# The last GEMM of a decoder layer in seven block products, with the operand sums made on GpSimd

## The chip, the cores and the metric

The kernel runs on one core of one Trainium2 chip. Its engines are TensorE (PE, with its weight loads as PEld), VectorE (DVE), ScalarE (ACT), GpSimd (POOL) and SyncE (SP, which here only issues DMAs). Each has its own instruction stream, carried out in order; they wait for each other with semaphores alone. The metric is the device time of one execution in microseconds (us), lower is better.

## The reference, cut to what matters

The reference is one step of a hybrid decoder layer for 512 prompt tokens and 64 sample tokens (8 sequences of 8), so T = 576 columns in all. A convolution branch and a sparse attention branch come first; the change doesn't touch them. Then follows the gated MLP, D_MODEL 2048, D_FF 5632:

```python
u = jnp.dot(h2, lp['w_up'])                      # 576 x 11264
uc = _dwconv_valid(u_hist, lp['w_dw_f'], lp['b_dw_f'])   # 3 taps along time
gate, val = jnp.split(uc, 2, axis=-1)
y = x1 + gt2 * jnp.dot(jax.nn.silu(gate) * val, lp['w_down'])
```

All is float32. The matrices are multiplied with each operand split into a high part h (rounded to fp32r by ScalarE) and a low part l (the difference, by GpSimd or VectorE): three matmuls, h·h, h·l and l·h, stand for one.

## The kernel before, in words

All data is held transposed, 128 features on the partitions and the 576 tokens along the row, in two halves of TH = 288. A matmul has a 128x128 weight tile and 288 columns.

**The up stage** (`product`, lines 1994 to 2022) runs over NU = 42 iterations i. Iteration i makes the value and the gate rows of feature tile i+2 as a product of 2x2 blocks: K halves by token halves on one side, value/gate by K halves on the other. It does so by seven block products p = 0 to 6 in place of eight (a Winograd form of Strassen's scheme). A product has two halves h, each of four weight tiles and three matmuls on each: 12 matmuls of one half, 24 of one product, 168 of an iteration. Four 512 KB blocks of `w_up` come into the four slots of `raw` (`block`, 780 to 798). The weight sides of products 1, 3, 4 and 6 are sums of these blocks, made by VectorE (`add_forms`, 2584). For each half ScalarE rounds the weights into `whi` (`form_hi`, 1294) and then GpSimd (products 0, 2, 3, 5, 6: `POOL_LO`, loop 923 to 930) or VectorE (products 1 and 4: `lo`, 2607) makes `wlo`, both f32 from two SBUF operands. GpSimd takes a half in two instructions of 256 columns. `whi` and `wlo` hold four halves, so ScalarE starts a half only when TensorE has ended the half four before (line 1297); this paces all engines to TensorE.

VectorE runs, in the same order in each iteration, the low parts of product 1, the value rows of the last iteration, `add_forms` 3 and 2, a convolution (`conv3`), the low parts of product 4, `add_forms` 4, a convolution, sums out of PSUM (`late_sum`, `gate_rows`), `gate` (silu(gate)·value into `gout[f % 2]`), `add_forms` 1 of the next iteration and `value_rows`. SP stores each `gout` tile in DRAM (`g_out`, 800).

**The down stage** (`down`, 1968) is plain: 11 groups g of four feature tiles (GT = 4), each read back from DRAM as one 1152 KB piece (`g_in`, 805), split into `gH` by ScalarE (`g_hi`) and `gL` by VectorE (`g_lo`). Within a group, eight weight pieces of 512 KB (m = 0 to 7) give 16 output tiles of 128 features; an output tile takes 4 x 3 x 2 matmuls, and VectorE adds each result times the gate to the residual row in SBUF (`residual`, 2490). That makes 11 x 16 x 24 = 4224 matmuls. In the last group the finished rows are transposed by TensorE (`y_tr`, 2039), copied out by ScalarE (`y_rows`, 1313) and stored.

```python
d = 8 * g + m
pe.wait_ge(s_lo, W0 + 10 * NU + d + 1)
for nn in range(2):
    n = 2 * m + nn
    pe.wait_ge(s_dy, 16 * g + n + 1)
```

Of the kernel before, what the change touches and what calls it, by code (L numbers as in the profile page):

```python
# [5 lines left out]
F32 = mybir.dt.float32  # L6
# [9 lines left out]
NS = DB * DS  # L16
# [173 lines left out]
def layer_program(nc, x_prompt, x_sample, cache_k, cache_v, cache_kidx, state_conv, state_ffn, page_table,  # L190
# [7 lines left out]
    with ctx:  # L198
# [119 lines left out]
        g32 = [at(o_c, "g32a", [128, GT, T]), at(4 * TB, "g32b", [128, GT, T])]  # L318
        gH = [at(o_c + 4 * TB, "gHa", [128, GT, T], F32R), at(XB, "gHb", [128, GT, T], F32R)]
        gL = [at(0, "gLa", [128, GT, T], F32R), at(XB + 4 * TB, "gLb", [128, GT, T], F32R)]  # L320
        gout = [four[:, CV:CV + T], four[:, CV + T:CV + 2 * T]]
        x1_far = nc.dram_tensor("x1_far", [KT, 128, T], F32, kind="Internal").ap()
        g_far = nc.dram_tensor("g_far", [FT, 128, T], F32, kind="Internal").ap()
# [14 lines left out]
        wlB = at(o_b + 8192, "wlB", [128, 2, 1024], F32R)  # L338
        yst = [tmp[:, 0, 0:512], tmp[:, 1, 0:512], sq[:, 0, 0:512], sq[:, 1, 0:512]]
# [87 lines left out]
        s_x1i, s_gi = [After(s_x[3], 16), After(s_x[4], 16), After(s_x2[0], 256), After(s_x2[1], 256)], [After(s_c, 32), After(s_early, 64)]  # L427
# [27 lines left out]

        def raw_in(s, i):
            return s_raw[s], 16 * (RAW0[s] + i + 1)
# [85 lines left out]
        def _(sp):  # L543
# [236 lines left out]
            def block(i, s):  # L780
# [12 lines left out]
                if i < NU:  # L793
                    col = v * DFF + f * 128
                    src, width = rows(wup[h * 1024:h * 1024 + 1024, col:col + 128], 8), 128
                else:
                    src, width = rows(wdn[0:GT * 128, s * 256:s * 256 + 256], GT), 256
                sp.dma_start(raw[:, s, :].rearrange("p (k n) -> p k n", n=width), src).then_inc(s_raw[s], 16)

            def g_out(f):  # L800

                sp.wait_ge(s_gt, f + 1)
                sp.dma_start(g_far[f], gout[f % 2]).then_inc(s_go[f % 2].sem, 16)

            def g_in(g, free):

                for a in range(2):
                    sp.wait_ge(*s_go[a].at(16 * (2 * g + 2)))
                sp.wait_ge(*free)
                sp.dma_start(g32[g % 2][:, :, :], g_far[GT * g:GT * g + GT].rearrange("k p t -> p k t")).then_inc(s_gi[g % 2].sem, 16)  # L810

            def x1_in(a, free):

                sp.wait_ge(*free)
                sp.dma_start(x1T[:, 4 * a:4 * a + 4, :], x1_far[4 * a:4 * a + 4].rearrange("k p t -> p k t")).then_inc(s_x1i[a].sem, 16)
# [3 lines left out]
            g_out(0)  # L819
            for i in range(NU - 1):  # L820
                block(i + 1, 3)
                block(i + 1, 2)
                if i % 4 == 3:
                    rows_ready(i // 4)
                    ffn_out(i // 4, i // 4 % 2)
                block(i + 1, 0)
                block(i + 1, 1)
                g_out(i + 1)
            last = NU - 1
            g_in(0, product_done(last, 1))  # L830
            for s in (3, 2, 0, 1):
                block(NU, s)
            for a in range(4):
                x1_in(a, product_done(last, 4))
                if a == 0:
                    g_out(FT - 2)
            g_in(1, product_done(last, 3))
            for g in range(NG):
                for m in range(8):
                    d = 8 * g + m  # L840
                    if d >= 4:
                        sp.wait_ge(s_lo, W0 + 10 * NU + d - 3)
                        sp.dma_start(raw[:, d % 4, :].rearrange("p (k n) -> p k n", n=256),
                                     rows(wdn[g * GT * 128:g * GT * 128 + GT * 128, m * 256:m * 256 + 256], GT)).then_inc(s_raw[d % 4], 16)
                    if g == 0 and m == 6:
                        g_out(FT - 1)
# [1876 lines left out]
```

## Time and profile before

| what | value |
|---|---|
| median of 3 runs | 2958.98 us (2956.8 to 2962.22) |
| the profiled execution | 2958.14 us, its span 2956.5 us |
| granted TensorE clock, mean | 0.971 |
| busy: PE, DVE, ACT, POOL | 94%, 59%, 36%, 50% |
| up stage, from the first to the last matmul of line 2020 | 1419 to 2369 us |
| down stage, from the first to the last matmul of line 1982 | 2372 to 2946 us |

The profile covers one execution. Times in its views are us from the start of the span. A matmul's duration there is 0.3 us, but they are pipelined, and one starts each 0.13 us: what a stretch costs TensorE is read from the chain or from starts, not from durations. A row of the timeline that says x8 merges eight instructions of one kind that follow each other; its second number is from the start of the first to the end of the last.

### The profile page before, as it was taken

How to read it: one execution, taken by the hardware profiler on the slowest of the kernel's cores; microseconds unless marked ns; L12 is line 12 of the kernel's file. 1: busy time of each engine (PE TensorE's matmuls, PEld its weight loads, DVE VectorE, ACT ScalarE, POOL GpSimd, SP SyncE). 2: the span in 40 equal slices, each digit the busy share in tenths (PEclk: the TensorE clock that was granted, in tenths of full speed). 3: DMA queues.
4: the chain of work that ended last, by engine and by line, in shares of the span. 5: the costliest groups of instructions: out<-in, count | busy, mean ns of one | idle time of the engine just before them, and what ended most of it. 6: DMA issues, size and time to landing. Idle time of an engine off the chain costs nothing.

```text
span 2956.5 us, 52668 instructions
## 1 busy us (share of the span) xinstructions
PE 2778.2 (94%) x20368; PEld 2531.7 (86%) x20368; DVE 1739.9 (59%) x3011; ACT 1067.3 (36%) x1970; POOL 1489.3 (50%) x1894
## 2 busy tenths in 40 slices
PE   5798899999989888998999999999999999999999
PEld 2287488889974558997999999999999989999998
DVE  2224469999877643225767776777776744444342
ACT  2212423332114433215555555555555522121212
POOL 0044344443340054446677777777777744445453
PEclk8899999999999999998999999999999999999999
DMA  8832255562248783343234333333433452332323
GB/s 274 273 108 59 64 177 176 176 180 60 73 142 304 223 255 117 120 136 87 66 106 118 106 104 115 110 100 110 121 99 106 137 188 99 102 118 95 118 80 100
DMA packets 473921, 391.94 MB, mean 133 GB/s; under 512 B 29416, under 2 KB 402820, under 8 KB 473092
## 3 DMA queue, kind: packets, MB, share of 16 engines
q1 hardware_dynamic: 462914, 363.24, 40.1%
q0 software_dynamic: 8704, 19.27, 2.1%
q10 hardware_dynamic: 2075, 6.34, 0.7%
q8 instruction: 148, 2.42, 0.3%
q14 instruction: 80, 0.66, 0.1%
HBM read 363.85 MB, written 25.66 MB: 132 GB/s over the span
## 4 chain that ended last, share of the span: by engine, by line
PE 76%; DVE 12%; DMA 3%; POOL 3%; issue 3%; ACT 2%; ACTq 0%; SPq 0%; DVEq 0%; POOLq 0%
PE ps L2020 30%; PE ps L1432 17%; PE ps L1982 17%; PE ps L1466 3%; DMA raw<-in_w_ada 3%; DVE ye L2289 2%; DVE yb L2286 2%; POOL wlo L934 2%; DVE prod L2270 1%; DVE scP L2197 1%; PE ps L1844 1%; POOL wlo L929 1%; PE ps L1598 1%; POOL wlo L880 1%; PE ps L1891 1%
## 5 line engine op out<-in xcount | busy, mean ns | idle before, releaser
L929 POOL TENSOR_TENSOR wlo<-raw,whi 128x256 fp32r<-128x256 f32 x672 | 579.9, 894 | 250.7 <-ACT whi L1300 250.7
L880 POOL TENSOR_TENSOR wlo<-raw,whi 128x256 fp32r<-128x256 f32 (+1 forms) x424 | 358.7, 876 | 474.3 <-ACT whi L979 474.3
L934 POOL TENSOR_TENSOR wlo<-raw,whi 128x256 fp32r<-128x256 f32 x352 | 273.1, 807 | 297.1 <-ACT whi L1322 297.1
L2020 PE MATMUL ps<-XH,whi 128*128 128x288 f32 x1344 | 397.9, 296 | 7.2 <-POOL wlo L929 7.2
L1432 PE MATMUL ps<-XH,whi 128*128 128x288 f32 (+1 forms) x1760 | 392.0, 304 | 8.2 <-POOL wlo L880 6.7
L2020 PE MATMUL ps<-XH,wlo 128*128 128x288 f32 x1344 | 397.7, 296 | 0.0
L2020 PE MATMUL ps<-XL,whi 128*128 128x288 f32 x1344 | 397.7, 296 | 0.0
L2020 PE MATMUL ps<-x1R,whi 128*128 128x288 f32 x1344 | 396.4, 295 | 0.0
L1432 PE MATMUL ps<-XL,whi 128*128 128x288 f32 (+1 forms) x1760 | 379.6, 297 | 0.0
L1432 PE MATMUL ps<-XH,wlo 128*128 128x288 f32 (+1 forms) x1760 | 378.3, 296 | 0.0
L1300 ACT ACTIVATE whi<-raw 128x512 fp32r<-128x512 f32 x420 | 263.7, 629 | 272.1 <-PE ps L2020 237.7
L1432 PEld LDWEIGHTS ps<-XH,whi 128*128 128x128 f32 (+1 forms) x1760 | 283.9, 190 | 28.3 <-issue 16.4
L979 ACT ACTIVATE whi<-raw 128x1024 fp32r<-128x1024 f32 (+1 forms) x106 | 111.2, 1052 | 523.1 <-PE ps L1432 386.6
L2496 DVE TENSOR_TENSOR yS<-ps,adaT 128x64 f32<-128x64 f32 x192 | 43.0, 224 | 422.2 <-PE ps L1982 330.6
L1432 PEld LDWEIGHTS ps<-XL,whi 128*128 128x128 f32 (+1 forms) x1760 | 285.8, 190 | 0.0
L1432 PEld LDWEIGHTS ps<-XH,wlo 128*128 128x128 f32 (+1 forms) x1760 | 284.8, 190 | 0.0
L2020 PEld LDWEIGHTS ps<-XH,whi 128*128 128x128 f32 x1344 | 253.2, 188 | 8.5 <-POOL wlo L929 5.8
L2020 PEld LDWEIGHTS ps<-x1R,whi 128*128 128x128 f32 x1344 | 255.5, 190 | 0.0
L2020 PEld LDWEIGHTS ps<-XL,whi 128*128 128x128 f32 x1344 | 253.5, 189 | 0.0
L1322 ACT ACTIVATE whi<-raw 128x1024 fp32r<-128x1024 f32 x88 | 93.5, 1062 | 441.7 <-PE ps L1982 439.0
L2020 PEld LDWEIGHTS ps<-XH,wlo 128*128 128x128 f32 x1344 | 252.9, 188 | 0.0
L1466 PE MATMUL ps<-raw,sums 128*32 128x512 f32 x768 | 153.5, 688 | 43.3 <-DMA raw<-in_w_ada 43.2
(378 smaller groups left out, 5993.8 us busy)
## 6 DMA issues: line engine op xcount, KB each, us to landing
raw<-in_w_ada SPq DMA_DIRECT2D x192, 512.0 KB, 4.8
raw<-in_w_up SPq DMA_DIRECT2D x176, 512.0 KB, 4.3
raw<-in_w_down SPq DMA_DIRECT2D x88, 512.0 KB, 3.4
raw<-in_w_in SPq DMA_DIRECT2D x68, 512.0 KB, 5.2
Vp<-in_cache_v POOLq DMA_DIRECT2D x128, 128.0 KB, 4.3
raw<-in_w_out SPq DMA_DIRECT2D x32, 512.0 KB, 3.9
g_far<-four SPq DMA_DIRECT2D x44, 288.0 KB, 2.4
raw<-in_cache_k SPq DMA_DIRECT2D x64, 128.0 KB, 2.3
```

Of the source, the lines that this page charges most:

```text
L880: last = G.tensor_tensor(l[:, a:a + width // 4], raw_of(u, m)[:, a:a + width // 4], h[:, a:a + width // 4].bitcast(F32), ALU.subtract)
L929: last = G.tensor_tensor(lp[:, a:a + 256], src[:, a:a + 256], hp[:, a:a + 256].bitcast(F32), ALU.subtract)
L934: last = G.tensor_tensor(wlo[:, d % 2, a:a + 256], raw[:, d % 4, a:a + 256], whi[:, d % 2, a:a + 256].bitcast(F32), ALU.subtract)
L979: A.activation(parts(u, m)[0][:, 0:width], raw_of(u, m)[:, 0:width], ACT.Copy)\
L1300: A.activation(w_half(whi, i, p, h), form_of(p)[:, h * 512:h * 512 + 512], ACT.Copy).then_inc(s_hi, 1)
L1322: A.activation(whi[:, d % 2, :], raw[:, d % 4, :], ACT.Copy).then_inc(s_hi, 1)
L1432: ins = mm(dst[:, t, :], wt, x(k0 + k, t), start=st, stop=sp_)
L1466: ins = mm(ps_all[g:g + 32, bk, :], csT[:, kt, :], raw[:, s, kt % 2 * 512:kt % 2 * 512 + 512], start=kt < 4, stop=kt >= KT - 4)
L1982: ins = mm(pair(2 if nn else 0)[:, t, :], wt, x[g % 2][:, k, t * TH:t * TH + TH], start=k == 0 and wt is hp and x is gH, stop=k == GT - 1 ...
L2020: ins = mm(dst, wt, x(4 * h + k), start=h + k == 0 and wt is a and x is xh, stop=h == 1 and k == 3 and wt is b)
L2286: STT(even, hist[:, k:k + SEQ], w_tap(i, k), even, ALU.mult, ALU.add).then_inc(s_pe_, 1)
L2289: STT(odd, hist[:, k:k + SEQ], w_tap(i, k), odd, ALU.mult, ALU.add).then_inc(s_po, 1)
```

## The change

The down stage becomes 22 rounds (NDR) of the seven products, with the machinery of the up stage. The 44 feature tiles (22 pairs) are taken in six chunks q: chunk 0 has two pairs, chunks 1 to 5 have four each. A chunk's activations come as seven forms (four blocks as they are, three sums). A round has eight weight tiles of 128x128 per block and slot: in rounds 0 and 1 (chunk 0) four output pairs by two feature pairs, after that two output pairs by four feature pairs. So a round has 7 x 8 x 3 = 168 matmuls of 288 columns, and 22 rounds 3696.

- **Sums of the gate rows.** After every second tile, GpSimd makes four sums of 128x288 from the two `gout` tiles (`gate_forms`), between its low parts of products 2 and 3 of each odd iteration, 21 times in the up stage, and the last ones in round 0 ahead of product 6. SP then stores seven blocks for the pair, by four DMAs, where it stored two tiles by two. The fourth sum waits for the third, and the second for the first.
- **The weights** go through `form_hi`, `lo`, `add_forms` and GpSimd's loop, which now runs over NU + NDR turns. A block comes by two DMAs (four in chunk 0).
- **The forms** are read from DRAM one by one (`form_in`), rounded by ScalarE (`down_form_hi`) and split by VectorE (`down_form_lo`, 1152 columns, 576 in chunk 0) while the round before and after the turn of a chunk run: four of them in the last round of a chunk, three in the first of the next.
- **The products** of all chunks are added up in SBUF: `acc` holds 7 products of 8 pairs. In round 0 ScalarE copies all out of PSUM, in round 1 it copies one half and VectorE the other; from round 2 on VectorE adds each PSUM result (288 columns) to `acc`, 14 a round (`evac`). Banks are taken in turn: four in rounds 0, 1 and 21, eight in rounds 2 to 17, five in rounds 18 to 20.
- **The end.** In rounds 18 to 21 (chunk 5) VectorE also combines the seven sums to output blocks (`combine`, 14 additions of 128x288 a round) and adds gate and residual (`rows_out`, four rows a round). The residual rows are read back one by one (`x1_in`). From round 19 on TensorE transposes four rows a round between the products.

The core of the diff:

```diff
-            for d in range(8 * NG):
-                pool.wait_ge(s_hi, WD + d + 1)
-                for a in range(0, 1024, 256):
-                    last = G.tensor_tensor(wlo[:, d % 2, a:a + 256], raw[:, d % 4, a:a + 256],
-                                           whi[:, d % 2, a:a + 256].bitcast(F32), ALU.subtract)
-                last.then_inc(s_lo, 1)
+            def gate_forms(j):
+                ...
+                pool.wait_ge(s_gt, 2 * j + 2)
+                (b0, b1), (b2, b3) = ((g[:, 0:TH], g[:, TH:T]) for g in gout)
+                G.tensor_tensor(tB[:, 0:TH], b1, b0, ALU.subtract).then_inc(s_fm.sem, 1)
+                pool.wait_ge(*s_fm.at(4 * j + 1))
+                G.tensor_tensor(b1, b3, b1, ALU.subtract).then_inc(s_fm.sem, 1)
+                G.tensor_tensor(tB[:, TH:T], b3, tB[:, 0:TH], ALU.subtract).then_inc(s_fm.sem, 1)
+                pool.wait_ge(*s_fm.at(4 * j + 3))
+                G.tensor_tensor(tD[:, 0:TH], b2, tB[:, TH:T], ALU.subtract).then_inc(s_fm.sem, 1)
+
+            for i in range(NU + NDR):
                 for p in POOL_LO:
+                    if p == 3 and i % 2 and i < NU:
+                        gate_forms(i // 2)
+                    if p == 6 and i == NU:
+                        gate_forms(FT // 2 - 1)
                     for h in range(2):
                         pool.wait_ge(s_hi, W0 + 14 * i + 2 * p + h + 1)
...
+            def g_out(j):
+                done = s_go[j % 2].sem
+                sp.wait_ge(*s_fm.at(4 * j + 4))
+                for to, src in ((0, gout[0]), (2, gout[1]), (4, tB[:, :])):
+                    sp.dma_start(g_far[j, to:to + 2].rearrange("a p t -> p a t"), halves(src)).then_inc(done, 16)
+                sp.dma_start(g_far[j, 6], tD[:, 0:TH]).then_inc(done, 16)
...
+            def down(r, p):
+                i = NU + r
+                q, c, m0 = down_round(r)
+                if m0 == 0:
+                    pe.wait_ge(s_g, 4 + 7 * q + p + 1)
+                xh, xl, _ = form_slot(q, p)
+                for a in range(8 // c):
+                    h = a * c // 4
+                    if a * c % 4 == 0:
+                        pe.wait_ge(*lo_done(i, p, h))
+                    ...
+                    before = [k for k in range(n) if EV[k][3] == b]
+                    if before:
+                        pe.wait_ge(*evac_done(before[-1]))
+                    ...
+                    for k in range(c):
+                        o = (a * c + k) % 4 * 128
+                        wh, wl = hp[:, o:o + 128], lp[:, o:o + 128]
+                        for wt, x in ((wh, xh), (wh, xl), (wl, xh)):
+                            ins = mm(bank(b, 128, 0, TH), wt, x[:, k, :], ...)
...
+            for r in range(1, NDR):
+                ...
+                lo(i, 1)
+                if r > 1:
+                    evac(r - 1, 6)
+                if fresh:
+                    down_form_lo(q, 4)
+                add_forms(i, 3)
+                add_forms(i, 2)
+                evac(r, 0)
+                if fresh:
+                    down_form_lo(q, 5)
+                add_forms(i, 4)
+                evac(r, 1)
+                if fresh:
+                    down_form_lo(q, 6)
+                lo(i, 4)
+                for p in range(2, 5):
+                    evac(r, p)
+                    if turn:
+                        down_form_lo(q + 1, p - 2)
+                if r < NDR - 1:
+                    add_forms(i + 1, 1)
+                evac(r, 5)
+                if turn:
+                    down_form_lo(q + 1, 3)
```

ScalarE's stream in the down stage, shortened:

```diff
+            for n in range(14 * NDR):
+                r, p, h = n // 14, n % 14 // 2, n % 2
+                if r < 2:
+                    for a in (2 * h, 2 * h + 1):
+                        if r == 0 or a % 2 == 0:
+                            evac(r, p, a)
+                ahead = n + 4
+                if ahead < 14 * NDR:
+                    form_hi(NU + ahead // 14, ahead % 14 // 2, h)
+                if n == 7:
+                    silu_gate(FT - 1)
...
```

## Rows read from the trace of the kernel before

**Rows 1.** The page: busy us (share of the span) and instructions of each engine.

```profile
PE 2778.2 (94%) x20368; PEld 2531.7 (86%) x20368; DVE 1739.9 (59%) x3011; ACT 1067.3 (36%) x1970; POOL 1489.3 (50%) x1894
```

**Rows 2.** Four stretches: length, then busy time of each engine, granted clock, DMA.

```profile
1442.00:2369.00 927.00, 926.28 (x6974) 925.34 (x6972) 653.76 (x952) 494.99 (x1008) 683.45 (x827) 1.00 0.38 111
2369.00:2383.00 14.00, 7.08 (x51) 6.81 (x51) 6.54 (x14) 5.07 (x11) 8.07 (x12) 0.90 1.05 393
2383.00:2946.00 563.00, 562.29 (x4230) 560.03 (x4230) 231.96 (x705) 117.38 (x117) 263.23 (x340) 1.00 0.32 103
2946.00:2956.50 10.50, 3.86 (x30) 2.82 (x28) 1.14 (x4) 4.30 (x12) 0.00 (x0) 0.87 0.60 169
```

**Rows 3.** The chain that ended last, 2300 to 2957: start, length, what.

```profile
2305.36 60.60 PE ps L2020 x456
...
2512.62 44.71 PE ps L1982 x336
...
2908.78 0.44 PE ps L2044 x4
2909.22 0.11 PE ps L2045
```

**Rows 4.** Timeline of POOL in iteration 37: start, length, instruction, idle before.

```profile
2259.80 6.92 POOL L929 TENSOR_TENSOR wlo<-raw,whi 128x256 fp32r<-128x256 f32 x8 [2.60 <-ACT whi L1300]
2269.22 3.04 POOL L929 TENSOR_TENSOR wlo<-raw,whi 128x256 fp32r<-128x256 f32 x4 [2.50 <-ACT whi L1300]
```

**Rows 5.** Timeline of POOL, 2264.6 to 2266.3: the last four of those eight.

```profile
2263.90 2.83 POOL L929 TENSOR_TENSOR wlo<-raw,whi 128x256 fp32r<-128x256 f32 x4
```

**Rows 6.** Timeline of PE at iteration 37: first matmul of each half of product 3.

```profile
2266.71 0.30 PE L2020 MATMUL ps<-XH,whi 128*128 128x288 f32 x1
...
2268.31 0.30 PE L2020 MATMUL ps<-XH,whi 128*128 128x288 f32 x1
```

**Rows 7.** Timeline of DVE in iteration 37.

```profile
2259.05 1.22 DVE L2595 TENSOR_TENSOR raw<-raw 128x1024 f32<-128x1024 f32 x1
2260.31 1.64 DVE L2599 TENSOR_TENSOR raw<-sums,raw 128x1024 f32<-128x1024 f32 x1
2261.87 0.82 DVE L2568 SCALAR_TENSOR_TENSOR ps<-cin,vT,ps 128x592 f32<-128x592 f32 x1
...
2265.99 1.29 DVE L2611 TENSOR_TENSOR wlo<-raw,whi 128x512 fp32r<-128x512 f32 x1 [2.42 <-ACT whi L1300]
2267.74 0.69 DVE L2611 TENSOR_TENSOR wlo<-raw,whi 128x512 fp32r<-128x512 f32 x1 [0.46 <-ACT whi L1300]
2268.35 1.22 DVE L2604 TENSOR_TENSOR sums<-raw 128x1024 f32<-128x1024 f32 x1
```

**Rows 8.** Groups by line and shape: count, busy us, mean ns.

```profile
L2618 DVE TENSOR_TENSOR u<-p,ps 128x288 f32<-128x288 f32 x41 | 18.3, 447 | 0.0
L2679 DVE TENSOR_TENSOR gLa<-g32a,gHa 128x2304 fp32r<-128x2304 f32 x1 | 2.6, 2553 | 0.0
L1307 ACT ACTIVATE p<-ps 128x288 f32<-128x288 f32 x41 | 16.9, 412 | 35.1 <-PE ps L2020 35.1
L1300 ACT ACTIVATE whi<-raw 128x512 fp32r<-128x512 f32 x410 | 257.5, 629 | 260.2 <-PE ps L2020 230.1 <-DMA raw<-in_w_up 29.3 <-DVE raw L2599 0.8
L2497 DVE SCALAR_TENSOR_TENSOR x1T<-ps,adaT,x1T 128x288 f32<-128x288 f32 x176 | 89.3, 508 | 0.2 <-issue 0.2
L880 POOL TENSOR_TENSOR wlo<-raw,whi 128x160 fp32r<-128x160 f32 x8 | 5.0, 657 | 7.6 <-ACT whi L979 7.6
```

**Rows 9.** The page's DMA issues: line, count, KB each, median us to landing.

```profile
raw<-in_w_up SPq DMA_DIRECT2D x176, 512.0 KB, 4.3
g_far<-four SPq DMA_DIRECT2D x44, 288.0 KB, 2.4
```

**Rows 10.** Timeline of SP, 2230 to 2300.

```profile
2264.01 9.03 SPq L798 DMA_DIRECT2D raw<-in_w_up  x4
2275.64 0.34 SPq L803 DMA_DIRECT2D g_far<-four  x1
```

More of the change, by code:

```diff
@@ L794, in block @@
                     col = v * DFF + f * 128
-                    src, width = rows(wup[h * 1024:h * 1024 + 1024, col:col + 128], 8), 128
-                else:
[L797 to L803, printed above, removed]
@@ L825, in _ @@
                     ffn_out(i // 4, i // 4 % 2)
+                if i == NU - 1:
+                    for p in range(4):
+                        form_in(0, p)
                 block(i + 1, 0)
                 block(i + 1, 1)
[L828 to L846, printed above, removed]
-                    if g == 1 and m == 2:
-                        rows_ready(10)
-                        ffn_out(10, 0)
-                    if m == 5 and g + 2 < NG:
-                        g_in(g + 2, (s_g, 4 + g + 1))
@@ L860, in _ @@
+            for t in range(12, KT):
+                y_out(t)
             sp.wait_ge(s_end, 16)
@@ new lines, in evac @@
+            def evac(r, p):
+                q, c, m0 = down_round(r)
+                for a in range(8 // c):
+                    n = EV_AT[r, p, a]
+                    if n not in EV_DVE:
+                        continue
+                    dve.wait_ge(s_used, W0 + 2 + 14 * (NU + r) + 2 * p + a * c // 4 + 1)
+                    to, src = acc[:, m0 + a, p, :], bank(EV[n][3], 128, 0, TH)
+                    if q == 0:
+                        V.tensor_copy(to, src).then_inc(s_q.sem, 1)
+                    else:
+                        if p == 0:
+                            for b in range(7):
+                                dve.wait_ge(*evac_done(EV_AT[(m0 + a) // 4 if q == 1 else r - 4, b, (m0 + a) % 4 if q == 1 else a]))
+                        TT(to, to, src, ALU.add).then_inc(s_q.sem, 1)
+                if q == 5:
+                    combine(r, m0, p)
@@ new lines, in rows_out @@
+            def rows_out(m0, v, t0):
+                dve.wait_ge(*s_x1i[t0 % 4 // 2].at(32 * (t0 // 4 + 1)))
+                for a in range(2):
+                    n, x = 2 * (m0 + a) + v, xr[t0 % 4 + a]
+                    gp, gs = adaT[:, 80 + n, 0:1], adaT[:, 80 + n, 1:NC].unsqueeze(2).to_broadcast([128, DB, DS])
+                    left, right = (acc[:, m0 + a, k, :] for k in ((2, 4) if v else (5, 6)))
+                    to = acc[:, m0 + a, 3 if v else 5, :]
+                    link.hold(TT(by8(right[:, SEQ - TH:TH]), by8(right[:, SEQ - TH:TH]), gs, ALU.mult))
+                    STT(to, left, gp, x[:, 0:TH], ALU.mult, ALU.add)
+                    STT(right[:, 0:SEQ - TH], right[:, 0:SEQ - TH], gp, x[:, TH:SEQ], ALU.mult, ALU.add)
+                    link.catch()
+                    TT(right[:, SEQ - TH:TH], right[:, SEQ - TH:TH], x[:, SEQ:T], ALU.add).then_inc(s_dy, 1)
@@ L2682, in _ @@
+            for p in range(2):
+                down_form_lo(0, p)
+            value_rows(NU - 1, True)
+            lo(NU, 1)
+            add_forms(NU, 3)
+            add_forms(NU, 2)
+            down_form_lo(0, 2)
+            down_form_lo(0, 3)
+            lo(NU, 4)
+            down_form_lo(0, 4)
+            add_forms(NU, 4)
+            down_form_lo(0, 5)
+            down_form_lo(0, 6)
             conv3(FT - 1, 1)
```

333 lines of the change are left out of this document (221 added, 112 removed).

## The prediction

> **What bounds the kernel now.** I read the page first: TensorE is busy 94% of the span, GpSimd 50%, VectorE 59% [rows 1]. A table by stages then shows both MLP stages full: in the up stage TensorE is busy 926.3 of 927 us, in the down stage 562.3 of 563; only the handover between them (7.1 of 14) and the last 10.5 us have gaps [rows 2]. The chain of waits gives the price of a matmul: 456 in 60.60 us is 132.9 ns in the up stage, 336 in 44.71 us is 133.1 ns in the down stage [rows 3]. So matmuls set the time, and one taken away is worth 133 ns, as long as nothing else becomes late. Next I looked at what is nearly late. GpSimd, 50% over the whole span, is busy 683 of 927 us in the up stage [rows 2]; the down stage is to get the up stage's machinery, so this is the engine to follow.
>
> **GpSimd's slack.** In iteration 37 its eight instructions for products 2 and 3 run from 2259.80 to 2266.73 without a pause [rows 4]; the last four, product 3's, take 2.83 us, 0.71 each [rows 5]. TensorE starts product 3's first half at 2266.71 and the second at 2268.31 [rows 6]. The second half's low part is done at 2266.73, 1.6 us ahead. The first four of the eight took 6.92 - 2.83 = 4.09 us, 1.26 more than the last four. Beside them VectorE ran L2595 and L2599, additions with both operands in SBUF; L2599 itself took 1.64 where the same shape takes 1.22. From 2261.87 VectorE ran L2568, which has an operand in PSUM, at its usual 0.82 us. At 2265.99 a split of 512 columns met GpSimd's last instruction and took 1.29; the next, with GpSimd idle, 0.69 [rows 7]. I read this as the two engines excluding each other, instruction by instruction, where both of VectorE's operands lie in SBUF. A 1024-column addition then costs a running GpSimd about 1.0 us, a 512-column split by proportion 0.45 (estimates from these rows).
>
> The Trainium skill, "SBUF — State Buffer", section "Who interferes with whom", states it as a rule: a VectorE instruction with two SBUF inputs and a GpSimd instruction that reads SBUF exclude each other, whichever issues second waiting. The stretched rows agree with it in kind. By the whole durations that it calls for, the odd iteration priced below would stall 1.6 + 0.69 + 0.69 + 1.22 = 4.2 us instead of 3.4, and the sum would be 17 us longer, 3031; the 1.26 us above stand nearer to the smaller price.
>
> **The change, part by part.**
>
> *Matmuls.* 4224 - 3696 = 528 fewer, times 133 ns: -70.2 us. A round of 168 costs 168 x 0.133 = 22.3 us.
>
> *The old handover* goes: 14 - 7.1 = -6.9 us [rows 2]. What follows it is priced under rounds 0 and 1.
>
> *Sums of the gate rows in the up stage.* No row shows a GpSimd instruction of 288 columns; 160 take 0.66 [rows 8] and 256 take 0.71, so 0.66 to 0.8 each, and I take 0.77. Two of the four wait for the one before, so a set takes 3.2 us. Queued behind it on GpSimd are product 3's low parts, and TensorE waits for these. It starts where product 3's low parts started, 2263.90, and moves them from 2266.73 to 2269.9 against a need of 2268.31: 1.6 us of stall if VectorE did nothing. But VectorE's two splits and L2604 (2265.99 to 2269.57) used to fall mostly into GpSimd's pause, which ends at 2269.22 [rows 4, 7], and now fall into its run: 0.45 + 0.45 + 1.0 = 1.9 more. The first split met GpSimd's last instruction already before, so I take 1.8, together 3.4. ScalarE can't make up for it by starting earlier, since a buffer comes free only when TensorE ends the half four before. The next even iteration starts in step again, so nothing adds up: 21 x 3.4 = +71 us. Lower end: sums of 0.66 and no exclusion, 1.1 x 21 = 23. Upper end: the three cost GpSimd their whole length, 4.2 x 21 = 88.
>
> *Stores and loads.* SP issues four DMAs (1008 KB) for a pair where it issued two of 288 KB. They stand behind block 2 and ahead of blocks 0 and 1 of the next iteration. A store of 288 KB lands in 2.4 us and a block in 4.3 [rows 9]; four issues of 0.34 us and the transfer delay block 0 by 2 to 4 us, of which the four blocks, issued over 9 us in iteration 37, leave room for one or two [rows 10]. The rest lies under the stall above, by which the iteration is longer. I take 0; with that cover gone it is up to 1.5 x 21 = 31.
>
> *Rounds 0 and 1.* ScalarE gets 28 copies out of PSUM in round 0 at 0.41, beside its 14 roundings of 0.63 [rows 8], the last convolution's taps and seven forms. It stands in order: the copies of product 0 are behind the taps and forms of the handover, and TensorE's product 1 needs their banks. Followed from instruction to instruction, product 2 starts some 6 us late. Then the activation for the last gate waits for VectorE's two last convolutions, which stand behind five form splits; copies and roundings behind it hold TensorE some 4 us. The last four sums (3.2) come straight ahead of product 6: 2 more. Together +12 (6 to 18). In round 1 VectorE's copies stand behind two additions while the next product wants the same four banks: +3 (0 to 6).
>
> *Turns of a chunk.* In a plain round GpSimd's 20 instructions take 14.2 us and VectorE's SBUF-only ones 4 x 0.69 + 4 x 1.22 = 7.6; these exclude each other, so 21.8 of 22.3 us are taken. The 14 additions to `acc` (0.45, one operand in PSUM) don't count there. Each turn adds seven splits of 1152 columns over two rounds; between 1.22 for 1024 and 2.55 for 2304 columns [rows 7, 8] that is 1.35 each, 9.5 us. Two rounds then want 53.1 of 44.6 us. Some of it overlaps at the edges of instructions; followed through both rounds, product 3 of the first round of a chunk is 2 to 3 us late and products 0 and 4 each about 1: 5 us a turn, times 5, +25 (5 to 42). Plain rounds: `add_forms` 4 moves from the pause into the run of products 2 and 3, 0.5 each, times 8: +4 (0 to 8).
>
> *Rounds 18 to 21.* VectorE gets 14 more additions of 288 columns (0.45 as L2618) and four rows of two long instructions (0.51 for the longer [rows 8]) and two short ones, some 1.2 each: 6.3 + 4.8 = 11.1 us beside the 7.6 + 6.3 = 13.9 of a plain round, nearly all SBUF-only and so between GpSimd's instructions. With the waits for these the round wants 27 to 30 us of VectorE, against 22.3 and four transposed rows (0.55 each [rows 3]) of TensorE. The five banks let TensorE run ahead by two products only. 4.5 a round: +18 (8 to 30).
>
> *The end.* After the last product come an addition, two sums, two rows, transposes, copies and the store: about the 10.5 us of now [rows 2]. I take 0 (-2 to +3).
>
> **Sum.** -70.2 - 6.9 + 71 + 12 + 3 + 25 + 4 + 18 = +56. On the profiled execution, 2958.1 (0.8 below the median, which I neglect): 3014 us.
>
> **The rivals.**
> 1. *The exclusion hardly bites, and the change is faster.* For it: 1.6 us of slack in every product 3, and plain rounds that are only just full. Against it: 4.09 against 2.83 us for the same four instructions. Stall per odd iteration 1.6 (34), rounds 0 and 1 11, turns 5, end rounds 12: -77 + 62 = -15, so 2943. With the other prices as forecast, it decides at (77 - 62)/21 = 0.7 us of stall per odd iteration; with these smaller ones at 2.3.
> 2. *TensorE stays the bound everywhere.* -77 + 6 for the handover: 2887. For it: the up stage does 168 matmuls in step now. Against it: 3.2 us of sums against 1.6 us of slack.
> 3. *The stores are late as well.* The last block then meets no cover: 3014 + 31 = 3045. For it: 1008 KB ahead of a block on one queue. Against it: the iteration is longer by the stall.
> 4. *VectorE's lateness carries from round to round in the down stage*, since `evac`, splits and additions stand in one order: turns and end rounds at their upper ends, 17 + 12 = +29: 3043; together with rival 3, 3074.
>
> **How the numbers follow.** Forecast 0.56, rival 1 0.21, rival 2 0.06, rivals 3 and 4 0.17. The forecast's own range is 2975 to 3050. For 8 in 10 the range reaches down to the middle of rival 1 and up over rivals 3 and 4: 2940 to 3060. About 0.2% (6 us) is what a measurement here can tell from no change. Faster: most of rival 1, rival 2 and the forecast's low edge, 0.25; the same 0.06; slower 0.69.
>
> **What would show it.** In the profile after, odd iterations of the up stage last 25 to 26 us and even ones 22.3, with TensorE waiting for GpSimd ahead of product 3; matmuls number 528 fewer; the handover and round 0 show ScalarE holding copies; in the first round of a chunk TensorE waits at product 3; in rounds 18 to 20 VectorE is busy over 90%. If odd iterations last 22.3, or if TensorE's share in the down stage stays at 99%, the forecast is wrong.

## The result, and the profile after

The changed kernel takes 3034.8 us (median of 4 runs, 3026.6 to 3043.6) where the kernel before takes 2958.7 beside it: a ratio of 1.0261 [1.0242, 1.0279]. It is slower by 76 us, with 528 matmuls fewer (of the matmul records on the page 532 fewer, of the weight loads 528). The forecast was 3014, slower. The profiled execution is the highest of the four, 3043.6 us with a span of 3041.9.

The page of the kernel after, busy us of each engine, beside [rows 1]:

```profile
PE 2761.5 (91%) x19836; PEld 2493.5 (82%) x19840; DVE 1948.2 (64%) x2928; ACT 1193.6 (39%) x2263; POOL 1746.6 (57%) x2070
```

TensorE has less to do and a smaller share; GpSimd and VectorE have 260 and 210 us more. A table by stretches, beside [rows 2], says where the time lies. It begins with the up stage, then the gap, rounds 0, 1 and 2, round 3, the pair of rounds 5 and 6, and rounds 19, 20 and 21. Columns as there: length, busy time of TensorE's matmuls and weight loads, VectorE, ScalarE and GpSimd, the granted clock, DMA.

```profile
1448.00:2450.00 1002.00, 945.28 (x6977) 936.32 (x6975) 656.90 (x952) 492.50 (x1008) 779.79 (x910) 0.99 0.38 111
2449.80:2452.60 2.80, 0.32 (x3) 0.09 (x1) 1.00 (x2) 2.73 (x6) 2.05 (x3) 1.00 1.07 327
2452.60:2486.40 33.80, 26.77 (x168) 25.93 (x168) 17.86 (x22) 22.08 (x54) 20.39 (x25) 0.85 0.35 101
2486.40:2515.70 29.30, 24.72 (x170) 23.77 (x171) 21.74 (x25) 18.57 (x37) 22.39 (x22) 0.96 0.68 208
2515.70:2541.50 25.80, 23.37 (x170) 22.73 (x170) 20.02 (x25) 10.92 (x17) 20.24 (x20) 0.98 0.30 85
2541.30:2564.00 22.70, 22.59 (x170) 22.32 (x169) 15.49 (x23) 8.85 (x14) 19.58 (x22) 1.00 0.33 94
2586.60:2639.00 52.40, 47.37 (x339) 45.87 (x338) 42.74 (x52) 24.22 (x35) 44.49 (x41) 0.97 0.52 149
2930.80:2964.10 33.30, 28.02 (x189) 27.56 (x189) 29.93 (x53) 11.16 (x22) 19.91 (x22) 0.90 0.35 99
2964.10:2997.40 33.30, 27.82 (x189) 27.12 (x188) 28.75 (x53) 11.15 (x22) 18.11 (x20) 0.90 0.48 135
2997.40:3031.00 33.60, 26.54 (x190) 25.93 (x189) 27.91 (x60) 9.99 (x20) 14.01 (x16) 0.95 0.39 106
```

In the up stage TensorE now idles 57 of 1002 us, where it idled 0.7 of 927. From its first matmul to its last the stage takes 1024.0 us, 74.7 more than before: even iterations last 22.31 us as before, odd ones 25.67 to 26.98. In the down stage a plain round takes 22.6 us, near the 22.3 that its 168 matmuls need, but only eight of 22 rounds are plain: round 0 takes 33.8, a pair of turn rounds 52.4 and the last three rounds 33.3 to 33.6 each.

GpSimd's timeline in an odd iteration, beside [rows 4, 5] (start, length, instruction; the profile calls the two `gout` tiles `four`, `tB` `rstd` and `tD` `stage`, by the names of the memory that they share):

```profile
2282.76 4.13 POOL L1033 TENSOR_TENSOR wlo<-raw,whi 128x256 fp32r<-128x256 f32 x4 [2.08 <-ACT whi L1397]
2286.84 0.82 POOL L1016 TENSOR_TENSOR rstd<-four 128x288 f32<-128x288 f32 x1
2287.75 0.80 POOL L1018 TENSOR_TENSOR four<-four 128x288 f32<-128x288 f32 x1
2288.51 0.70 POOL L1019 TENSOR_TENSOR rstd<-four,rstd 128x288 f32<-128x288 f32 x1
2289.28 1.12 POOL L1021 TENSOR_TENSOR stage<-four,rstd 128x288 f32<-128x288 f32 x1
2290.37 4.21 POOL L1033 TENSOR_TENSOR wlo<-raw,whi 128x256 fp32r<-128x256 f32 x4
```

The reader sees the two halves of the predicted stall. The four sums stand between product 2's low parts and product 3's and take 3.5 us, and product 3's four instructions, 2.83 us before, take 4.21. TensorE's waits in the up stage name the engine (us in total, times, longest):

```profile
PE ps L2145 <- POOL wlo L1033: 60.0, 40, 2.4
```

ScalarE's wait for weight blocks is short meanwhile (29.3 us in the kernel before [rows 8]), so the stores cost nothing here:

```profile
ACT whi L1397 <- DMA raw<-in_w_up: 18.7, 11, 2.2
```

### The profile page after: what moved, and what is told of

Read it like the earlier page. It is cut to its first block, busy times and chain, and to the rows that moved or that the text cites. A ratio compares the mean times of both kernels' runs of the same rounds, so it can differ in the third digit from the quotient of the medians.

```text
span 3041.9 us, 52641 instructions
## 1 busy us (share of the span) xinstructions
PE 2761.5 (91%) x19836; PEld 2493.5 (82%) x19840; DVE 1948.2 (64%) x2928; ACT 1193.6 (39%) x2263; POOL 1746.6 (57%) x2070
## 4 chain that ended last, share of the span: by engine, by line
PE 61%; DVE 15%; POOL 12%; issue 5%; DMA 3%; ACT 3%; SPq 0%; ACTq 0%; DVEq 0%; POOLq 0%
PE ps L2145 23%; PE ps L1545 18%; PE ps L2107 9%; POOL wlo L1033 9%; DMA raw<-in_w_ada 3%; PE ps L1579 2%; DVE yb L2412 2%; DVE ye L2415 2%; DVE prod L2396 1%; ACT whi L1397 1%; DVE scP L2323 1%; POOL stage L1021 1%; PE ps L1957 1%; PE ps L2004 1%; PE ps L1755 1%
## 5 line engine op out<-in xcount | busy, mean ns | idle before, releaser
L1033 POOL TENSOR_TENSOR wlo<-raw,whi 128x256 fp32r<-128x256 f32 x1024 | 978.2, 984 | 352.8 <-ACT whi L1397 351.9
L964 POOL TENSOR_TENSOR wlo<-raw,whi 128x256 fp32r<-128x256 f32 (+1 forms) x424 | 350.4, 857 | 486.4 <-ACT whi L1076 486.4
L1397 ACT ACTIVATE whi<-raw 128x512 fp32r<-128x512 f32 x640 | 400.0, 629 | 572.9 <-PE ps L2145 322.3
L2145 PE MATMUL ps<-XH,whi 128*128 128x288 f32 x1344 | 405.5, 302 | 63.2 <-POOL wlo L1033 63.2
L2107 PE MATMUL ps<-fH,whi 128*128 128x288 f32 x1232 | 376.1, 305 | 54.8 <-DVE acc L2820 18.7
L2107 PE MATMUL ps<-fL,whi 128*128 128x288 f32 x1232 | 370.3, 301 | 0.0
L2107 PE MATMUL ps<-fH,wlo 128*128 128x288 f32 x1232 | 369.6, 300 | 0.0
L2107 PEld LDWEIGHTS ps<-fH,whi 128*128 128x128 f32 x1232 | 238.3, 193 | 67.3 <-issue 41.7
```

Source lines behind the costliest of these rows:

```text
L964: last = G.tensor_tensor(l[:, a:a + width // 4], raw_of(u, m)[:, a:a + width // 4], h[:, a:a + width // 4].bitcast(F32), ALU.subtract)
L1033: last = G.tensor_tensor(lp[:, a:a + 256], src[:, a:a + 256], hp[:, a:a + 256].bitcast(F32), ALU.subtract)
L1397: A.activation(w_half(whi, i, p, h), form_of(p)[:, h * 512:h * 512 + 512], ACT.Copy).then_inc(s_hi, 1)
L2107: ins = mm(bank(b, 128, 0, TH), wt, x[:, k, :], start=k == 0 and wt is wh and x is xh, stop=k == c - 1 and wt is wl)
L2145: ins = mm(dst, wt, x(4 * h + k), start=h + k == 0 and wt is a and x is xh, stop=h == 1 and k == 3 and wt is b)
```

## The experiments

Twelve kernels ran, each beside the kernel before on the same chip. Lengths of iterations and rounds are from first matmul to first matmul in each run's trace.

### Up stage: place, engine and stores of the gate-row sums

**The sums in GpSimd's next pause.**

```
-                    if p == 3 and i % 2 and i < NU:
+                    if p == 5 and i % 2 and i < NU:
                         gate_forms(i // 2)
```

> The four sums stand ahead of product 5's low parts, where GpSimd has a pause of 2.5 us in the kernel before, instead of ahead of product 3's; nothing else is moved. Theory A (place: GpSimd's order delays what stands behind the sums, and exclusion with VectorE adds to it): 3.2 us of sums fit into the pause and into 2.4 us of slack, odd iterations fall from 25.7 to between 22.3 and 22.9 us, the kernel to 2960 to 2980 us. Rival B (amount: both engines together want 21.8 + 3.2 = 25.0 us of an iteration of 22.3, wherever the sums stand): odd iterations stay at 25.0 or more, 3020 us. Rival C (the stores of the sums, or VectorE's gate that waits for them, hold the iteration): the store starts some 3 us later, odd iterations 26 us or longer, 3035 us or more.

Measured: 3038.4 us, 1.0265 [1.0232, 1.0298]. The stall ahead of product 3 is gone, and nothing is won: odd iterations take 23.7 to 27.1 us and even ones 23.0 to 25.1.

**Two sums ahead of product 2, two in the pause** (`gate_forms` in two parts, at `p in (2, 5)`).

> Two of the sums stand ahead of product 2's low parts and two ahead of product 5's, each pair in a pause of GpSimd of some 2.5 us. Theory A: no stall at all, odd iterations 22.3 to 22.5 us, 2955 to 2970 us. Rival B (amount): 25.0 us and 3020. Rival C (stores): no better than with all four in one pause.

Measured: 3019.1 us, 1.0207 [1.0168, 1.0246]; odd iterations 23.4 to 25.7, even ones 23.0 to 24.2.

**All four on VectorE**, behind the odd iteration's `conv3(f - 1, 1)`, nothing on GpSimd.

> VectorE makes the four sums, after its first convolution of the odd iteration, where it waits 2.4 us for ScalarE in the kernel before; GpSimd's stream is that of the kernel before, then the down rounds. In round 0 they stand behind the last gate on VectorE. Theory A: each sum lets one instruction of GpSimd pass and costs GpSimd 0.2 to 0.35 us, 1.1 us of product 3's slack of 1.6, so odd iterations 22.3 to 22.8 us; round 0 about 2 us shorter; 2955 to 2970 us. Rival B (amount): 4 x 0.45 more on both engines, 24.1 us, 3000. If the queue of GpSimd is not what matters, 25.7 us stay.

Measured: 3017.4 us, 1.0197 [1.0163, 1.0231]; odd iterations 23.1 to 25.7, even ones mostly 23.0. These three all missed, and in the same way: by the starts of the matmuls, TensorE idles 78, 53 and 54 us in product 0 of the 20 even iterations that follow an odd one, which is the whole excess of the stage, and next to nothing in the odd iterations, where the sums are made. So something that the product 3 stall had hidden came out. VectorE's timeline of the third shows it in an odd iteration:

```profile
2271.22 0.45 DVE L2734 TENSOR_TENSOR cin<-cin,ps 128x288 f32<-128x288 f32 x1
2274.55 0.69 DVE L2687 TENSOR_TENSOR four<-four,ps 128x512 f32<-128x512 f32 x1 [2.88 <-DMA g_far<-stage]
```

The next gate row waits 2.88 us until the stores of the pair before have left its buffer (`g_far<-stage` is the last of them). SyncE's timeline of the same run says why they are late and what stands behind them:

```profile
2265.78 1.09 SPq L864 DMA_DIRECT2D g_far<-four  x2
2266.91 0.54 SPq L864 DMA_DIRECT2D g_far<-rstd  x1
2267.49 1.27 SPq L865 DMA_DIRECT2D g_far<-stage  x1
...
2271.60 14.78 SPq L849 DMA_DIRECT2D raw<-in_w_up  x3
```

A pair's gate rows are summed, stored and overwritten within one odd iteration, and the 1008 KB stand ahead of two of the next iteration's four blocks. ScalarE's wait for these blocks in the up stage of the first and the third run:

```profile
ACT whi L1397 <- DMA raw<-in_w_up: 114.9, 23, 7.8
```

```profile
ACT whi L1377 <- DMA raw<-in_w_up: 103.2, 25, 6.4
```

TensorE's first matmul of the iteration behind those stores shows what it comes to:

```profile
2278.50 0.49 PE L2125 MATMUL ps<-XH,whi 128*128 128x288 f32 x1 [2.08 <-POOL wlo L1013]
```

So the late stores, and the blocks behind them, cost what rival 3 named as soon as their cover goes, and more: 53 and 54 us in the second and the third run, where it had 31.

**One addition out of the sums' way.** The sums stay where the change has them; VectorE's L2730 moves behind the convolution.

```
-                add_forms(i, 4)
                 conv3(f - 1, 0 if i else 1)
+                add_forms(i, 4)
```

> The sums stay on GpSimd ahead of product 3; in every up iteration VectorE runs its second convolution (a PSUM operand) before its fourth addition of weight blocks (both operands in SBUF), so that this addition no longer meets product 3's low parts on GpSimd. Theory A with exclusion: one instruction of 1.0 us less in GpSimd's run, stall 3.4 to 2.4, odd iterations 24.5 to 24.9 us, some 20 us less, 3015. Queue order alone, without exclusion: 25.7 us and no change in the time.

Measured: 3027.1 us, 1.0218 [1.0184, 1.0252]. Undisturbed odd iterations take 24.97 us for 25.67, even ones 22.31 as before: taking one 1024-column addition away from GpSimd's run is worth 0.7 us, and product 3's four instructions on GpSimd take 3.23 us for 4.21. That share of the stall is exclusion, shown by itself.

**The even iteration and early stores.** Both gate rows of pair j are there at the end of iteration 2j. Made then, the sums have a whole iteration until the buffers are wanted.

```
                 value_rows(i, False)
+                if i % 2 == 0:
+                    gate_forms(i // 2)      # on VectorE
...
             for i in range(NU):
+                if i % 2:
+                    g_out(i // 2)           # was behind block(i + 1, 2)
                 block(i + 1, 3)
```

> All four gate-row sums on VectorE at the end of every even up iteration (after both gate rows are made), and their stores issued at the head of the next iteration, ahead of its weight blocks and ten microseconds before them. Theory P (the port): the durations that GpSimd's operations and VectorE's operations with two SBUF sources have when alone add up to 22.2 us of an up iteration's 22.31, and the two exclude each other, so whatever is added to that sum lengthens the iteration: 4 x 0.46 = 1.8 us a pair, so a pair of iterations takes 46.2 us instead of 48.0 to 49.3 (44.6 in the kernel before), the up stage 983 us, the kernel about 2993. Theory O (place and order only): late GpSimd work and late stores were the whole loss; both are gone here, a pair takes 44.6 to 45.0 us, the kernel 2960 to 2968. Theory S (the stores steal the weight blocks' time wherever they stand): a pair stays above 47, the kernel 3010 or more.

Measured: 2959.8 us, 1.0008 [0.9992, 1.0024]. The whole loss of the up stage is gone: iterations take 22.31 and 22.5 us, and TensorE is busy without a gap:

```profile
1448.00:2366.00 918.00, 918.00 (x6918) 917.80 (x6918) 702.53 (x1030) 488.24 (x1003) 713.54 (x820) 1.00 0.40 120
```

ScalarE's wait for blocks fell with it:

```profile
ACT whi L1395 <- DMA raw<-in_w_up: 30.8, 17, 2.9
```

This is theory O. The strict form of P, in which whole durations add up, is refuted here, if narrowly: by the durations alone, 2 x 21.8 us of mutually exclusive work and 1.8 of sums would be 45.4 us, and the pair took 44.8 without a gap on TensorE.

**The same with one source in PSUM** (the gate product is written to PSUM, ScalarE copies it out, VectorE's sums read PSUM and SBUF).

> As the last one in place and stores, but the gate product is written to PSUM, ScalarE copies it to SBUF for the store, and VectorE makes each of the four sums with one source in PSUM and one in SBUF, in the same count and length (the last pair goes as in the changed kernel). Theory P (the port): nothing is added to the exclusive sum, so a pair of up iterations takes 44.6 to 45.0 us, the up stage 949 to 957, the kernel 2958 to 2968, about 30 us faster than with the sums from SBUF. Theory O: as fast as with the sums from SBUF, both at 2960 to 2968. Theory S: above 3010, as with the sums from SBUF.

Measured: 2962.2 us, 1.0012 [1.0, 1.0023], no faster than with the sums from SBUF. In the up stage nothing is left for the port to give.

**GpSimd in the early place.** The change's own engine, with `p == 2` for `p == 3` and the stores at the head of the odd iteration.

> The four sums stay on GpSimd, as in the changed kernel, but stand in the pause before product 2 of the odd iteration (ten microseconds before the gate row that wants their buffers, and not right before product 3's low parts), with the stores at the head of that iteration's transfers. Theory O (the place): GpSimd's pause there is 2.6 us, the four sums take 2.8 to 3.3, products 2 and 3 have 1.6 us of slack, so an odd iteration takes 22.5 to 23.5 us and the kernel comes to 2960 to 2985, near the one with the sums on VectorE. Theory G (GpSimd's 3.3 us a pair are too much in any place): a pair stays 2 to 3 us over 44.6, the kernel at 3000 to 3025.

Measured: 2980.4 us, 1.0062 [1.0041, 1.0083]; odd iterations 23.37 us, even ones 22.31. Place and stores are worth some 54 us of the loss, the engine 20; the odd iteration's extra 1.06 us lie ahead of product 2. GpSimd's timeline shows what the pause of 2.6 us had to take:

```profile
2190.74 0.81 POOL L1016 TENSOR_TENSOR rstd<-four 128x288 f32<-128x288 f32 x1
2191.63 1.14 POOL L1018 TENSOR_TENSOR four<-four 128x288 f32<-128x288 f32 x1
2192.72 1.68 POOL L1019 TENSOR_TENSOR rstd<-four,rstd 128x288 f32<-128x288 f32 x1
2194.49 1.56 POOL L1021 TENSOR_TENSOR stage<-four,rstd 128x288 f32<-128x288 f32 x1
```

The same four sums take 5.3 us there, where VectorE does a split and two additions of weight blocks at that time.

### Down stage: order or port

**One source of the added subtractions and additions from PSUM, and a mended round 0.**

```
-                TT(l, src, h.bitcast(F32), ALU.subtract).then_inc(s_g, 1)
+                other = h.bitcast(F32)
+                if q:
+                    other = bank(4, 128, 0, TH).unsqueeze(1).to_broadcast([128, 4, TH])
+                TT(l, src, other, ALU.subtract).then_inc(s_g, 1)
...
             down_form_lo(0, 3)
+            conv3(FT - 1, 1)
+            conv3(FT - 1, 0)
             lo(NU, 4)
```

> Two edits in the down stage, apart from each other by rounds. First, in the turns of a chunk and in the last four rounds VectorE's form subtractions (35 x 1.34 us alone) and the additions of the last four rounds (14 x 0.46 us a round) keep their number, length and place, but take their second source from a PSUM bank that nothing writes instead of from SBUF; this leaves out the low parts of four-tile operand forms and the final additions of the products. Theory P (the port): the exclusive sum is 53.8 us in a pair of turn rounds and 35 us in an end round; without these it is 44.4 and 28.6, so a pair falls from 52.4 to 45 or 46 and an end round from 33.4 to 28 or 29 (2.2 of it transposes): about 5 x 6.5 + 3 x 5 = 47 us less. Theory O (VectorE's own queue and the order of its work): the number and length of VectorE's instructions are the same, so a pair stays at 51 to 52.4 and an end round at 32 to 33.4. Second, in round 0 VectorE's last two convolutions go ahead of its low parts of product 4, and ScalarE copies the first products out before the last tap and the last three operand forms: round 0 falls from 33.8 to 26 or 27 us by either theory. The kernel: 2980 by P, 3027 by O.

The bank holds nothing that belongs there: this kernel leaves out the low parts of the forms and the final additions, and only its time is read.

Measured: 3005.5 us, 1.0156 [1.0139, 1.0173], with the up stage as in the changed kernel. Round 0 takes 28.2 us for 33.8. The pair of rounds 5 and 6 takes 46.5 for 52.4, with as many instructions of VectorE in it. Groups by line in that pair, first of the changed kernel:

```profile
L1033 POOL TENSOR_TENSOR wlo<-raw,whi 128x256 fp32r<-128x256 f32 x33 | 38.7, 1201 | 7.6 <-ACT whi L1397 7.6
...
L2803 DVE TENSOR_TENSOR fL<-fR,fH 128x1152 fp32r<-128x1152 f32 x7 | 12.4, 1768 | 0.0
```

and of this one:

```profile
L1033 POOL TENSOR_TENSOR wlo<-raw,whi 128x256 fp32r<-128x256 f32 x32 | 29.4, 947 | 10.9 <-ACT whi L1397 10.8
...
L2807 DVE TENSOR_TENSOR fL<-fR,ps 128x1152 fp32r<-128x1152 f32 x7 | 9.4, 1343 | 0.0
```

A subtraction of 1152 columns falls from 1768 to 1343 ns, the length that was predicted for it alone, and GpSimd's low parts, which nobody touched, from 1201 to 947. That is the port, and it makes up 6 us of a pair. In the last rounds the run says less: they took 33.8, 31.6 and 29.5 to their last matmul or the next round's first, but with four PSUM banks for five.

**The same work in a better order** (on top of the sums in the even iteration and the mended round 0).

```
                 add_forms(i, 2)
                 evac(r, 0)
+                if fresh:
+                    down_form_lo(q, 4)      # was ahead of add_forms(i, 3)
...
-                    form_in(q + 1, 2)       # SyncE: ahead of blocks 2 and 0
-                    form_in(q + 1, 3)
                     block(i + 1, 2)
                     block(i + 1, 0)
+                    form_in(q + 1, 2)
+                    form_in(q + 1, 3)
```

> The sums on VectorE in the even iteration with early stores, round 0 as in the last experiment on the down stage, and two new orders of the same work. In the turns VectorE takes the weight sums ahead of the operand forms that are wanted later, and the weight blocks go ahead of the forms' loads; in the last four rounds the final additions of a product stand behind the weight sums of the next round, and one instruction adds two tiles (7 of 576 columns for 14 of 288 a round). Theory O (order): the pairs of turn rounds fall from 52.2 by 3 to 5 us (five of them), rounds 19 and 20 from 33.4 to 28 to 30, round 0 by 5.6; the kernel at 2920 to 2940. Theory P (the port is full in these rounds, as its exclusive sum of 53.8 us a pair says): order gives nothing there; a pair stays within 1 us of 52, an end round falls only by the shorter additions (1 us), the kernel at 2948 to 2956.

Measured: 2983.8 us, 1.0082 [1.0066, 1.0098], worse than both theories. The pair takes 29.1 and 24.7 us: against the run with the sums in the even iteration the second round won 3.4, and the first lost 5.3. ScalarE's wait in that first round names it:

```profile
ACT fH L1416 <- DMA fR<-g_far: 6.5, 1, 6.5
```

The third form's load, put behind two weight blocks, came late, and ScalarE held the weight copies behind it. In the last rounds (35.0 and 39.5 us) the rows that I had put off held the loads and stores that wait for them in SyncE's queue: in rounds 19 to 21 SyncE waits 79.3 us for VectorE's rows, where it waited 52.6.

**And the forms through PSUM** (ScalarE copies each form there as well).

> As the last one, and ScalarE also copies each four-tile operand form to PSUM (35 x 1.1 us), from where VectorE takes one source of its 35 form subtractions; the products of the down stage rotate over five PSUM banks instead of eight. Nothing is left out. Theory P: the pairs of turn rounds lose the 9.4 us of exclusive work and fall to 46 or 47 us, 25 us less in all than in the kernel before this one. Theory O: no more than 1 us a pair. Against both: ScalarE's copy waits for VectorE's subtraction before it, and its weight copies stand behind; if that decides, pairs are as long or longer.

Measured: 3005.6 us, 1.0158 [1.0136, 1.0181]; the pair at 58.6. It stands on the same late load, so it tells nothing of the port.

**The loads where they were.** Only VectorE's order in the turns is kept; in the last rounds one instruction adds two tiles, the last addition moves behind the next round's first weight sums, and SyncE issues next blocks, output rows, late loads in this order.

```
+                P = [acc[:, m0:m0 + 2, k, :] for k in range(7)]
+                plus = lambda x, z: TT(P[x], P[x], P[z], ALU.add)
...
                 evac(r, 0)
+                if r > 1:
+                    combine(r - 1, 6)
```

> The sums on VectorE in the even iteration with early stores, round 0 mended, and of the last two experiments only what their traces speak for: in the turns the weight blocks and the forms' loads go back to the changed kernel's order (the third form's load behind the blocks had cost 5 us a turn), VectorE's new order stays; in the last four rounds the last addition of a round and its output rows stand behind the next round's weight sums for products 3 and 2 and its first evacuation only, each addition takes two tiles at once, and SyncE issues the weight blocks of the next round, then the output rows, then the loads that wait for late rows. Theory O (order): a pair of turn rounds 48 to 49.5 us for 52.2, rounds 19 and 20 at 28 to 31 for 33.4, round 0 at 28.4 for 32.5; the kernel at 2930 to 2942, faster than the kernel before by 0.6 to 1%. Theory P (the port is full in these rounds): the first round of a pair gives back what the second gains, a pair stays at 51 to 52.5, end rounds at 32 to 33, the kernel at 2950 to 2957.

Measured: 2940.9 us, 0.9937 [0.9921, 0.9953]: faster than the kernel before by 18 us and than the changed one by 94. Round 0, the pair, and rounds 19 and 20 in its table by stretches:

```profile
2372.10:2400.20 28.10, 25.22 (x168) 24.78 (x168) 19.30 (x22) 22.05 (x55) 22.00 (x25) 0.90 0.41 121
2500.50:2549.60 49.10, 45.98 (x338) 44.62 (x337) 41.08 (x51) 24.35 (x35) 43.11 (x41) 1.00 0.56 159
2834.30:2865.60 31.30, 26.32 (x188) 25.91 (x189) 30.37 (x49) 11.04 (x22) 21.31 (x22) 0.95 0.43 126
2865.60:2897.60 32.00, 26.89 (x190) 25.83 (x189) 29.20 (x45) 11.07 (x22) 20.71 (x21) 0.95 0.50 146
```

Against the run with the sums in the even iteration, which has the changed kernel's down stage, order, in the end rounds with the additions merged in twos, takes 2.7 us out of this pair (51.9 there) and 2.4 and 1.1 out of the two end rounds (33.7 and 33.1). VectorE is still busy 30.4 of 31.3 us in round 19: there order has little left to give. The pair refutes the strict form of P more widely than the up stage: the prediction's 53.1 us of exclusive work, by whole durations, ran in 49.1.

**Both together.**

> The fastest kernel so far (order mended, loads where they were) and in it the copies of the four-tile operand forms to PSUM, from where VectorE takes one source of its 35 form subtractions; the products of the down stage rotate over five PSUM banks for eight. The first trial of this stood on the order of loads that cost 5 us a turn by itself, so it told nothing of the port. Theory P: without the 9.4 us of work with two SBUF sources a pair of turn rounds falls from 49.1 to 46 to 47 us, as it did to 46.5 where the second source was only a stand-in; the kernel at 2926 to 2934. Theory A (ScalarE's order): its copy to the one staging area waits for VectorE's subtraction before, weight copies stand behind, and what the port gives is lost there; a pair at 49 to 53, the kernel at 2940 to 2960.

Measured: 2950.4 us, 0.9964 [0.995, 0.9977], slower than without the copies by 9 us in the medians. The pair takes 51.4 us, and ScalarE's waits in the down stage say theory A, with TensorE's for the low part that comes late:

```profile
ACT ps L1429 <- DVE fL L2831: 30.7, 15, 4.7
PE ps L2118 <- DVE fL L2831: 14.2, 5, 2.9
```

What the port gives is there: TensorE's waits for GpSimd's low parts fall from 9.4 to 1.1 us. The five banks in place of eight explain little: TensorE's waits for VectorE's additions to `acc` are 24.5 us, and 21.6 without the copies.

## Why the prediction was right, and where its sizes were off

The mechanism and the sign were right, the likeliest case came about, and 3034.8 lies 21 us above the forecast.

*Matmuls.* As predicted: 528 fewer, and in plain rounds TensorE is never far from 133 ns each.

*Sums in the up stage, +71.* Measured +74.7. Fourteen of the 21 odd iterations are 3.2 to 3.4 us longer than in the kernel before, the predicted figure; its parts are shown too (sums of 3.5 us in GpSimd's queue ahead of product 3, and 1.4 us of stretch on the four instructions behind, of which the fourth experiment takes away 0.98, worth 0.7 to TensorE). Two small misses cancel in it: I had 3.2 for the sums and 1.8 for the stretch. The other seven are 4.0 to 4.5 us longer, of which below. The Trainium skill, "SBUF — State Buffer", section "Who interferes with whom", has a VectorE instruction with two SBUF inputs and a GpSimd instruction that reads SBUF lock each other out. The stretched rows agree in kind; by whole durations I had a stall of 4.2 us an iteration, and the trace has 3.2 to 3.4, near the 3.4 that I had taken.

*Stores, 0 with up to 31 if the cover goes.* Right on the first: no cost in the changed kernel. Too small on the second: with the stall gone, TensorE lost 53 and 54 us behind late stores in two runs, 2.7 us a pair of iterations where I had 1.5. I had not seen that the stores also hold the next gate row by its buffer.

*Rounds 0 and 1, +15; turns, +25; plain rounds, +4; rounds 18 to 21, +18: 62 in all.* Here two terms were too small. Counted over 22.31 us a round, and without transposed rows (0.55 us each), the trace has: gap and round 0 14.3 (12 predicted); rounds 1 and 2 10.4 (3, and 5 for their turn); the four other turns 29.8, 7.5 each (5 each); plain rounds 2.3 (4); rounds 19 to 21 26.9, 9 each (4.5 each over four rounds). Together 84, so 22 us more than forecast, which is the miss.

The step that failed is the one of the followed queues: I let a turn's extra exclusive work overlap "at the edges of instructions" and took 5 us of an excess of 8.5; measured is 7.5, and the PSUM run shows that without the exclusion 6 of these go. The places were right: in rounds 6, 10 and 14 TensorE loses 4.0 to 4.7 us in product 3 (I had 2 to 3) and 2.2 in product 0 (1), and nothing in product 4 (1). In round 0 it waits for ScalarE's copies out of PSUM, as forecast, 4.2 us in product 1 and 6.7 in product 5; at product 6, where I had put 2 us for the last sums, nothing is lost.

In the end rounds I had the 27 to 30 us of VectorE right (29.9, 28.8, 27.9 busy, so 90 to 83%, a little under the 90% that I named as a sign) and its consequence wrong: TensorE falls behind by 9 us a round and not by 4.5. It waits in these three rounds for banks that VectorE has yet to empty, and ScalarE waits for VectorE's weight sums, which stand behind `combine`:

```profile
PE ps L2107 <- DVE acc L2820: 17.8, 7, 3.7
ACT whi L1397 <- DVE raw L2725: 22.7, 3, 7.7
ACT whi L1397 <- DVE sums L2717: 16.2, 3, 5.7
```

The better order took 5.5 of these 27 us away. What the rest is made of, VectorE's amount of work (30.4 of 31.3 us in that order) or the few banks (five, four in round 21), no run separates. Rival 4 named this, with 29 us over turns and end rounds; it came true by some 20.

*What the change in one sentence cost:* -70 of matmuls and -7 of handover, +75 in the up stage and +84 in the down stage's transitions make +82, of which the profile shows 79 from the up stage's start to the end; the other 6 of its 85 us lie before the up stage, where nothing was changed. These terms are those of the profiled execution, the slowest of the four; by the medians the change costs 76. All 75 of the up stage went away by the sums' place, their stores and their engine (VectorE for GpSimd, 20 of the 75), and some 19 of the down stage by order, with the seven products kept.

## What to carry to other kernels

Before work is added to an engine with slack, ask which buffers it holds and which transfers stand behind it: a stall can hide a second loss of the same size, and only removing it shows that. When two engines exclude each other, add up their exclusive work per round; near the length of the round, part of what is added is paid for, by both, as in the turns here. The sum by whole durations is a warning and no bound: 53.1 us of it ran in 49.1. Moving a load in a queue is as much a change of order as moving an instruction: follow who waits for it first.

## What was not expected of the hardware

The granted clock falls behind some of the new stalls. In the kernel before it is 1.00 throughout the up stage [rows 2]. The six microseconds behind the stall in two odd iterations of the kernel after, first in one of 26.9 us, then in one of 25.8:

```profile
2195.00:2201.00 6.00, 5.82 (x33) 5.47 (x33) 2.32 (x4) 1.26 (x2) 3.64 (x5) 0.72 0.84 269
```

```profile
2292.00:2298.00 6.00, 5.19 (x37) 4.99 (x38) 3.33 (x4) 1.26 (x2) 4.77 (x7) 1.00 0.83 267
```

TensorE stood idle for 2.3 us ahead of product 3's first half in both, and for 0.2 and 0.4 us ahead of its second. In the first, part of the stretch then ran at the level of 1.2 GHz (0.72 on the mean), and the iteration is 1.1 us longer; in the second the clock stayed at 2.4 GHz. Seven of the 21 odd iterations were lengthened so in this execution. Whether it makes the runs spread is not shown: the changed kernel's four lie within 17 us, the kernel before's within 5 beside them and within 16 beside the first four experiments. In the table above rounds 0, 19 and 20 have 0.85 to 0.90; how much of these rounds' excess is the clock, and how much the waits that brought it down, no run here separates. So a stall of TensorE can cost more than its length.

GpSimd's 288-column subtraction takes 0.70 to 0.82 us undisturbed and up to 1.68 beside VectorE's SBUF-only work; a set of four took 3.5 or 5.3 us in the two places shown, by the same code.
